# Output projections of two attention stages issued one block at a time over the following chunk

**Profiler page.** The page is one execution under the profiler, slowest core; times in us unless marked ns, Lnnn a source line. Parts: engine busy times, 40 slices in busy tenths (PEclk is TensorE's granted clock), DMA queues, the critical chain, the costliest instruction groups (busy, mean ns, idle before and its releaser), DMA issues.

```text
span 3063.4 us, 38915 instructions; the slowest of 8 cores (3052.5 to 3063.4 us)
## 1 busy us (share of the span) xinstructions
PE 2502.5 (82%) x11986; PEld 1026.6 (34%) x11986; DVE 927.5 (30%) x1367; ACT 1427.8 (47%) x1998; POOL 638.6 (21%) x711
## 2 busy tenths in 40 slices
PE   2555888888877649899999598779888894999999
PEld 1111333334322214464444243222322221444444
DVE  1455333333244441132212265331212222111111
ACT  2455766776755521121221377888677681100100
POOL 4687422100111143011102344100101014100000
PEclk9666888889877869999999799789999996999999
DMA  7312963304312239311205410400012014920110
GB/s 139 96 49 40 138 85 51 46 1 131 72 69 69 69 103 179 76 56 52 66 28 121 100 42 7 84 1 1 28 42 69 28 42 97 164 69 25 45 56 28
DMA packets 146016, 204.19 MB, mean 67 GB/s; under 512 B 9504, under 2 KB 95904, under 8 KB 145824
## 3 DMA queue, kind: packets, MB, share of 16 engines
q0 software_dynamic: 58752, 73.82, 16.6%
q1 hardware_dynamic: 87072, 127.89, 13.3%
HBM read 221.46 MB, written 54.00 MB: 90 GB/s over the span
## 4 chain that ended last, share of the span: by engine, by line
PE 67%; DVE 9%; issue 7%; ACT 6%; POOL 4%; DMA 4%; POOLq 1%; another core or an unknown queue 1%; DVEq 0%; ACTq 0%; SPq 0%
PE ps L769 20%; PE ps L780 11%; PE ps L719 10%; PE ps L691 8%; PE ps L663 4%; PE ps L722 4%; PE ps L586 4%; DVE arena L1138 3%; ACT arena L870 2%; DMA arena<-ada 2%; POOL arena L1340 2%; PE ps L589 2%; PE ps L564 1%; DVE arena L1154 1%; POOL arena L1316 1%
## 5 line engine op out<-in xcount | busy, mean ns | idle before, releaser
L870 ACT ACTIVATE arena<-ps 128x1024 bf16<-128x1024 f32 (+5 forms) x856 | 760.3, 930 | 388.9 <-PE ps L691 384.8
L769 PE MATMUL ps<-arena 128*128 128x512 bf16 (+1 forms) x3168 | 655.8, 370 | 67.9 <-DMA arena<-h_n 60.8
L719 PE MATMUL ps<-arena 128*128 128x512 bf16 (+5 forms) x1712 | 527.5, 394 | 60.7 <-DVE arena L1122 22.5
L691 PE MATMUL ps<-arena 64*128 64x512 bf16 (+7 forms) x1712 | 417.8, 399 | 153.5 <-DVE mod L1098 51.6
L769 PEld LDWEIGHTS ps<-arena 128*128 128x128 bf16 x3168 | 311.2, 98 | 411.3 <-issue 79.8
L1340 POOL TENSOR_SCALAR arena<-arena,mod 128x512 bf16<-128x512 f32 (+1 forms) x112 | 172.6, 1554 | 1305.0 <-DVE arena L1194 1304.9
L986 ACT ACTIVATE arena<-ps 128x512 bf16<-128x512 f32 (+1 forms) x198 | 113.4, 573 | 639.1 <-PE ps L769 632.0
L780 PE MATMUL ps<-arena 128*128 128x512 bf16 (+1 forms) x1584 | 329.5, 371 | 18.4 <-DMA arena<-wd 18.4
L1260 DVE TENSOR_TENSOR arena<-ps,arena 128x512 bf16<-128x512 f32 (+1 forms) x198 | 130.7, 661 | 544.8 <-PE ps L769 530.9
L691 PEld LDWEIGHTS ps<-arena 64*128 64x128 bf16 (+1 forms) x1712 | 109.8, 98 | 499.5 <-issue 489.9
L1183 DVE SCALAR_TENSOR_TENSOR arena<-ps,mod,arena 128x512 f32<-128x512 f32 (+1 forms) x144 | 100.5, 719 | 441.3 <-PE ps L780 295.3
(11 more groups left out here) (105 smaller groups left out, 1873.2 us busy)
## 6 DMA issues: line engine op xcount, KB each, us to landing
arena<-ada POOLq DMA_DIRECT2D x192, 128.0 KB, 6.6
arena<-xin SPq DMA_DIRECT2D x8, 2048.0 KB, 9.8
h_n<-arena SPq DMA_DIRECT2D x16, 1024.0 KB, 6.6
arena<-h_n SPq DMA_DIRECT2D x16, 1024.0 KB, 7.5
x_mid<-arena SPq DMA_DIRECT2D x32, 512.0 KB, 2.8
arena<-x_mid SPq DMA_DIRECT2D x8, 2048.0 KB, 12.5
arena<-wd POOLq DMA_DIRECT2D x44, 256.0 KB, 54.0
arena<-wg POOLq DMA_DIRECT2D x48, 192.0 KB, 17.2
```

What stands on the lines that cost most here:

```text
L691: ins = e.matmul(pb[b + j][:, 0:hi - lo], lhs, rhs, start=True, stop=True)
L719: ins = e.matmul(pb[B + j][:, lo:hi], lhs, P[:, j, 0:hi - lo], start=(i == 0), stop=last)
L769: ins = e.matmul(pb[b][:, 0:N], m[w][gi][:, k, fo:fo + 128], h[:, k, 0:N], start=(k == 0), stop=(k == 7))
L870: e.activation(m['PT'][PTS[key]][:, :, 0:hi - lo], pair[SLOT[key]][:, :, 0:hi - lo], AF.Exp, scale=96 ** -0.5 if kind == 'mla' else 0.125) ...
```

**Starting point.**

| | before |
|---|---|
| median of 3 runs | 3063.06 us |
| profiled execution: its own time | 3064.96 us |
| its span (core 5, the slowest; the others 3052.5 and up) | 3063.4 us |
| TensorE busy | 2502.5 us (82%) |
| ScalarE busy | 1427.8 us (47%) |
| VectorE busy | 927.5 us (30%) |
| GpSimd busy | 638.6 us (21%) |
| chain that ended last: TensorE, VectorE, waiting for nothing shown, ScalarE | 67%, 9%, 7%, 6% |
| 900 to 980 us (in A0b): TensorE, VectorE, ScalarE busy of 80 us; granted clock | 57.2, 34.2, 41.5 us; 0.81 |
| 2180 to 2320 us (in A1, differential part): the same of 140 us | 123.1, 31.3, 98.2 us; 1.00 |

**Reference program.**

```python
def even_mixer(...):                       # layer 0
    o_a = dense attention, 8 heads         # stage A0a
    o_b = neighbourhood attention, 8 heads # stage A0b: 8 x 16 patch + context keys
    o = concatenate([o_a, o_b]) @ p['w_out']
def odd_mixer(...):                        # layer 1
    o_c = windowed GQA, 8 heads            # stage A1, first part
    o_d = rms_norm(differential attention, 4 heads) * (1 - lam_init)   # stage A1, second part
    o = concatenate([o_c, o_d]) @ p['w_out']
x = x + g1 * o
x = x + g2 * swiglu(modulate(rms_norm(x)), ...)
```

**Change tried.** The projection of a chunk becomes eight `op` steps of one block (8 matmuls, one bank) in place of four of two. In A0b they stand at positions 5, 8, 11, ..., 26 of the next chunk's list and `nss` at 30 (before: 5, 8, 11, 14 and 19); in A1 at 13, 21, 27, 33, 39, 45, 51, 57 and `nss` at 64 (before: 10, 13, 16, 19 and 24). The next chunk's list has 32 or 40 positions in A0b and 72 in the differential part. In one step of the list VectorE now does an ended group's work before the residual, and the residual is one block. ScalarE's squares stay one instruction for two blocks, after the odd one.

```diff
             if kind in ('na', 'dif'):
-                o = 10 if kind == 'dif' else 5
-                todo = {o: [('op', c, 0)], o + 3: [('op', c, 1)], o + 6: [('op', c, 2)], o + 9: [('op', c, 3)], o + 14: [('nss', c)]}
-                if len(units(kind, c)) == 2 or kind == 'na' and c == 4:
-                    pass
+                o = [5 + 3 * d for d in range(8)] + [30] if kind == 'na' else [13, 21, 27, 33, 39, 45, 51, 57, 64]
+                todo = {o[d]: [('op', c, d)] for d in range(8)}
+                todo[o[8]] = [('nss', c)]
...
-                fill((b, b + 1), key)
+                fill((b,), key)
...
-                for j in range(2):
-                    d = 2 * s[2] + j
-                    for k in range(8):
-                        rhs = m['mixB'][slot_of(st, c)][:, k - 4, 0:N] if k >= 4 else (mixA if st == 'A0b' else gq)[:, k, t0:t0 + N]
-                        ins = e.matmul(pb[b + j][:, 0:N], m['wo'][:, k, d * 128:(d + 1) * 128], rhs, start=(k == 0), stop=(k == 7))
+                d = s[2]
+                for k in range(8):
+                    rhs = m['mixB'][slot_of(st, c)][:, k - 4, 0:N] if k >= 4 else (mixA if st == 'A0b' else gq)[:, k, t0:t0 + N]
+                    ins = e.matmul(pb[b][:, 0:N], m['wo'][:, k, d * 128:(d + 1) * 128], rhs, start=(k == 0), stop=(k == 7))
...
-                    if k >= 2 and steps[k - 2][0] == 'op':
+                    if k >= 2 and steps[k - 2][0] == 'op' and steps[k - 2][2] % 2:
                         _, c, j = steps[k - 2]
+                        j //= 2
...
+                    for what in late.get(k - 4, []):
+                        group(st, what[1:])
                     if s[0] == 'ada':
                         modulation(s[1], s[2], 2 * SLOT[key], key)
                     if s[0] == 'op':
...
-                        residual(st, l, 1, c, 2 * j, b, m['x'])
-                        residual(st, l, 1, c, 2 * j + 1, b + 1, m['x']).then_inc(FREE_D[b].h, FREE_D[b].up(key))
-                    for what in late.get(k - 4, []):
-                        group(st, what[1:])
+                        residual(st, l, 1, c, j, b, m['x']).then_inc(FREE_D[b].h, FREE_D[b].up(key))
```

More of the change, by code:

```diff
@@ L970, in act @@
                             e.wait_ge(HST[slot_of(st, p)].h, HST[slot_of(st, p)][st, p])
-                        e.wait_ge(*res_op(st, c, j))
+                        e.wait_ge(*res_op(st, c, 2 * j))
+                        e.wait_ge(*res_op(st, c, 2 * j + 1))
                         e.activation(m['h2'][:, 2 * j:2 * j + 2, 0:N], m['x'][:, 2 * j:2 * j + 2, 0:N], AF.Square).then_inc(XSQ.h, XSQ.up((st, c, j)))
@@ L1147, in group @@
                     if p is not None:
-                        pk = (st, 'op', p, 3)
+                        pk = (st, 'op', p, 7)
                         e.wait_ge(FULL[2 * SLOT[pk]].h, FULL[2 * SLOT[pk]][pk])
```

**Effect.** The edit cost 1.9% of the run time.

The kernel became slower: 1.0193 times the time before, 95% interval 1.0128 to 1.0258. The profiled execution took 3147.9 us, another compared run 3103.39 us, against 3063.06 us before; the median of all five runs (3282.39 us) holds three in which the cores of one die ran at a lower granted clock, and those are left out of every comparison here.

What follows compares the result with a forecast made beforehand. TensorE was taken to bound A1's differential part (123 of 140 us), no engine A0b. Terms -13.5 - 14 + 9 + 12 + 2, about -5 us, gave 3058 us, 8 times in 10 between 3036 and 3077.

Steps and rivals of the forecast that it cites:

- TensorE is the limit in A1, no engine in A0b; only waits can go: A1's differential part: TensorE busy 123 of 140 us; A0b: steps wait for each other; the 576 projection matmuls stay.
- A1 gains 13.5 us: A1, three following chunks: 9 TensorE waits of 1.5 us for the value-bank copy go, as it runs under eight matmuls.
- A0b gains 14 us from smaller steps: A0b: waits for the residual (12.5 us) and for an exponential (11.0 us) may shrink, with smaller ScalarE holes; 14 us counted.
- The late `nss` costs 9 us at the chunk borders and 12 us in the tail: A0b: the `x` load holds VectorE about 7 us once and 1 us twice; in the tail about 12 us lost.
- The strongest way to the other side: A0b gains nothing from the spread, every `x` load late: 25 us lost against 13.5 gained, 3075 us; slower given 0.30.
- A1's tail loses 2 us: End of A1: the tail loses about 2 us, counted against the gains.

**Why the prediction was wrong.**

The forecast was 3058 us, a slight gain; the compared runs took 3103 and 3148 us. The main cause of the loss is the later place of the `nss` step (the sum of squares of the new residual stream) in A0b, the stage of neighbourhood attention. There is one `x` buffer, and the next chunk's `x` is loaded into it only when the norm behind `nss` has gone through all its blocks. With `nss` at position 30 in place of 19 and nothing else changed, A0b took 20.7 us longer and the kernel 1.0062 times its time. With the projection in eight steps of one block, close together, moving `nss` from 19 to 30 cost 33.5 us of A0b, about all of the 32.9 us that the change lost there. On core 5 the chain that ended last (the last instruction followed back, at each step, to what released it) runs through none of A0b's loads of `x` before, through three (30.6 us) after the change.

This cost was in the forecast, at 21 us. The steps that failed are the two gains set against it, 13.5 us in A1 (windowed and differential attention) and 14 us in A0b. So A0b was to grow by 7 us and A1 to shrink by 11.5; they grew by 32.9 and 8.8. Neither gain came: with A1's part of the change alone that stage took 8.2 us longer, and eight projection steps with `nss` left early took no waiting off TensorE.

- **TensorE is the limit in A1, no engine in A0b; only waits can go.** Right that the matmuls stay the same. But busy time moved as well as waits: in A0b TensorE was busy 202.8 us with eight close steps and `nss` early, at a granted clock of 0.83, and 212.0 us with `nss` late, at 0.77.
- **A1 gains 13.5 us, since the copy of the value banks (the PSUM banks that VectorE has to empty at the end of a group of 18 `att` steps) runs under a projection step.** The mechanism and its size were right: TensorE's waits for the copy fell from 22.5 to 9.5 us. The step that failed is taking this for the gain of the stage. The same change put the residual behind the whole group's work on VectorE, and nine score steps (the score matmuls of an `att` step) waited 1.3 us each for the slot that the residual frees, 11.8 us. With A1's part alone the kernel took 1.0005 times the time before. With the residual moved up behind the copy those waits went too, but waits for exponentials grew by 10.7 us, and the kernel took 1.0011 times the time before. TensorE's idle time in the stage stayed within 2.2 us through all three (102.4, 103.9, 104.6). That the loop of scores and exponentials over two slots sets the pace there is inferred from these waits; no run changed it. ScalarE by itself was not full: in that last run it waited 135.7 us for scores.
- **A0b gains 14 us from smaller steps.** Wrong, and the larger miss. The 14 us were not worked out from the waits (12.5 us for the residual over the whole kernel, 11.3 of them in A0b, and 11.0 us for exponentials). Waits of projection steps for an exponential did not shrink but grew to 30.9 us (9 times before, 23 after): a projection step takes one of the two score slots, and when it stands alone between score steps, TensorE first waits for the exponential that frees the slot. Eight steps kept close together, with `nss` early, made A0b 4.2 us shorter and the kernel no faster that could be measured (0.9984 to 1.0007), and that came from the higher granted clock: TensorE's idle time was 104.8 us against 101.9.
- **The late `nss` costs 9 us at the chunk borders and 12 us in the tail.** Right for steps of two blocks: with `nss` alone moved, chunk 0 grew by 8.2 us and the last chunk with the tail by 11.6 us on one core. (The 1.1 us a position that the 9 us rest on stand in no row; from `nss` to the next first projection step 26 positions took 39.4 us before and 15 took 29.4 us after, the norm's work included.) It was too little for steps of one block, where the same move cost half as much again, 33.5 us. Of the 12.8 us more, some 4 are idle time of TensorE and some 8 busy time, as the higher granted clock that eight steps had with `nss` early was lost. The waits grew as a third load of `x` came onto the chain and, in the tail, because two slots hold four blocks of projection in steps of two but two blocks in steps of one: TensorE ran 16 matmuls and not 32 ahead of the late `x`, and stood 7.7 us in place of 4.1.
- **The strongest way to the other side, 3075 us: every load of `x` late, 25 us lost in A0b.** This is what happened, and it was sized too small by 8 us in A0b; in A1 no gain stood against it. Four residuals, one for each 512-token chunk, waited 26.1 us in all for `x`, none before. In the first case the residual also held a score step of TensorE, 5.8 us, since it frees that step's slot, and a mask of VectorE behind it. The Trainium skill's page "PSUM — Partial Sum Buffer", section "Engine vs sequencer instructions", says that the queues of ScalarE, VectorE and GpSimd are strictly first in, first out. The trace agrees: a mask whose exponential had ended at 889.4 us started at 894.10, right behind the residual.
- **A1's tail loses 2 us.** Right: on one core the time from the last score step to the last projection step grew from 28.9 to 31.3 us.

What stays open: the cost of setting the eight steps three positions apart can't be separated in the change, since `nss` must stand behind the last of them; with `nss` late in both, it was between 0 and 8 us of A0b, 5 to 6 us of it idle time of TensorE. The smaller block and the group's work ahead of the residual were always changed together in A0b, so their shares are not known. That the load of `x`, and not another part of the late norm, is what costs is read from the chain; a second `x` buffer, which would show it, was not run. Why the granted clock was higher with eight close steps and `nss` early is not known. Also not followed further is the 4 us that the last feed-forward stage got back, beside a shorter first wait for its input (32.7 to 26.0 us).

**What to carry to other kernels.**

Before work is spread over a following stage, follow the buffer that it ends in: here the last step of the spread work freed the buffer for a load of about 10 us, and the room for that load was the distance that the spreading used up. Work that is to fill gaps but takes one of the slots of the loop that it is to fill need not fill anything: here cutting it smaller took no idle time off TensorE (101.9 us before, 104.8 with eight steps and an early `nss`), and spread out it waited for the slot 23 times in place of 9. A wait that is taken away is a gain only if the next wait in the loop does not grow; look at the waits of the instruction right after it in the same loop, and at what moves behind what on an engine that works in order. And compare idle and busy time apart: a stage can get shorter or longer by the granted clock alone.

**What was not expected of the hardware.**

After the change, a projection step of eight 512-column matmuls took 1.89 us in some places of A0b and 3.3 to 3.6 us in others, at a mean granted clock of 0.79 over the stage on core 5. The two times go with the granted clock: it was 0.55 from 884.4 to 887.9, with the step at 884.45 (3.40 us), and 0.50, half of full speed, over the one at 896.72 (3.57 us), and 1.00 over those at 903.20 and 909.87 (1.89 us each). TensorE had stood 4.81 us before the first of these and 5.84 us shortly before the second; but a step at 924.83 took 3.35 us, at 0.54, after a wait of only 1.24 us, so the length of the last wait does not tell the clock here. With the eight steps close together and `nss` early the stage's mean granted clock was 0.83, against 0.78 before, on the same core of two profiled executions, and TensorE was busy 201.9 us there in place of 210.6, for the same 922 matmuls in the trace.
